# Modulation blocks moved under an input projection, and a Fourier mixer at half its frequencies, in a two-layer diffusion backbone

## Chip, cores and metric

The kernel runs on one core of a Trainium2 chip. The time is device microseconds of one execution; a median of several is given where there are several. Engines are named as in the profile: PE is TensorE (PEld its weight loads), DVE is VectorE, ACT is ScalarE, POOL is GpSimd, SP is SyncE, which issues nearly all loads. A lower time is better.

## What is computed

Two layers over 256 latent and 256 context tokens of width 1024, all in float32. Only the start of the even layer is touched. It makes six modulation vectors of each layer from the conditioning vector by one wide product (1024 to 6144 columns, for the latent condition and the context condition), modulates a normalized input, projects it to 2048 columns, and feeds the first 512 to a Fourier mixer and the rest to an attention of eight heads over a neighbourhood of the grid:

```
def ada_modulation(cond, w_mod, b_mod):
    m = jax.nn.silu(cond) @ w_mod + b_mod
    return jnp.split(m, N_MOD, axis=-1)

def fourier_mix(u):
    b, n, _ = u.shape
    ug = u.astype(jnp.float32).reshape(b, n, FNET_GROUPS, FNET_GROUP_DIM)
    y = jnp.fft.fft2(ug, axes=(1, 3), norm='ortho').real
    return y.reshape(b, n, FNET_WIDTH).astype(u.dtype)
...
    sh1, sc1, g1, sh2, sc2, g2 = ada_modulation(c[:, None, :], mod_w, mod_b)
    csh1, csc1, cg1, csh2, csc2, cg2 = ada_modulation(c_ctx, mod_w, mod_b)
    h = modulate(rms_norm(x, norm_mix), sh1, sc1) @ w_in
    hc = modulate(rms_norm(xc, norm_mix), csh1, csc1) @ w_in
    u, q, k, v = jnp.split(h, cuts, axis=-1)
...
    o_lat = jnp.concatenate([fourier_mix(u), neighbourhood_attention(q, k, v, kc, vc, rpb)], axis=-1)
    x = x + g1 * (o_lat @ w_out)
```

Behind it come the dense SwiGLU of the even layer, the odd layer's grouped-query attention and S5 scan, and eight SwiGLU experts. They take the greater part of the time and stay as they are.

## The kernel before

**Blocks of weights.** Weights come through a ring of three slots (`ring`, `RING`), each of two halves of 1 MB. `EARLY` lists the first 28 loads in the order in which SyncE issues them: 24 modulation blocks of 512 columns (12 of the even, 12 of the odd layer) and four input projection blocks. `EARLY_SLOT` says which slot each takes. SyncE's `load` (L449) waits, before each load, until the last user of that slot has been read by TensorE, so a load behind it in the list waits too.

**Modulation.** `modulation(s)` (L536, matmuls at L547) multiplies one block with the conditioning vectors: 8 matmuls in 4 row groups, added up in one PSUM bank for a group of blocks (0 to 3, 4 to 11, 12 to 23). When a group is complete, VectorE copies the bank (`modulation_row`, L1451), TensorE turns it into columns (`modulation_turn`, L558), and VectorE adds biases and makes coefficients (`modulated`, L1461 to L1469). Group 0 is needed before the projection, group 1 before the second norm, group 2 for the gates behind the attention.

**Projection.** `w_in_even` works on float32 values split into two parts: ScalarE rounds a half block (`split_in`, L1159), VectorE forms the rest in place (L1538), TensorE makes three matmuls of 128x512 for each pair of a token tile and a chunk of 128 rows (L589 for block 0, L605 for blocks 1 to 3). Block 0 goes chunk by chunk over all four tiles, 12 matmuls a chunk; blocks 1 to 3 tile by tile, jobs j = 4 to 15 of 24 matmuls. The slot of a projection block is free only when all its jobs are done, because the rest lies in it. Blocks 4 and 5 of the modulation stand ahead of chunks 3 and 7 of block 0, blocks 6 to 11 behind every second job.

**Turn, Fourier, attention.** `qk_turn_even` transposes queries and keys (L621), with copies by ScalarE and VectorE. `fourier` runs 8 units u (two streams by four channel groups): a product over tokens with cosines and sines (L635, two matmuls of 512 columns), a ScalarE copy (L1196), a product over channels (L644, two matmuls of 256 columns), a VectorE copy into the output (L1580). `attention` runs 16 steps r of two heads and 128 queries each: scores (L658), bias add on VectorE for the latent steps 0 to 7 (L1593), maximum, exponential, scaling, transposes (L673), values (L690). Steps 0 to 7 have 512 keys, 8 to 15 (context) 256. Modulation blocks 12 to 23 stand one each in steps 0 to 11.

**GpSimd** runs one fixed sequence: constants and tables for the odd layer's S5 scan (`table`, L2112 to L2118, each with a store to memory), and between them the bias tables of the eight heads (`head_bias`, L2094, loads at L2078). Steps 2p and 2p+1 need heads 2p and 2p+1. Heads 0 and 1 come after table 7, heads 2 and 3 after table 11, then a table ahead of each of heads 4 to 7. Head 2 waits for the Fourier mixer, whose buffers it reuses:

```
                if h == 2:
                    pool.wait_ge(four_b, 8)
```

## Time and profile before

| | |
|---|---|
| Median of 3 runs | 1917.22 us (1913.81 to 1921.48) |
| Profiled execution: its own time, its span | 1918.17 us, 1916.0 us |
| PE busy, instructions | 1820.9 us (95%), 8938 |
| DVE, ACT, POOL busy | 1262.6, 1002.5, 313.0 us |
| Chain that ended last: PE, DMA | 91%, 4% |
| First projection matmul, start of the output projection | 46.76 us, 267.97 us |

Times in the views are microseconds from the span's start. The span is what lies between the first and the last instruction; the execution's own time holds 2.17 us more. A matmul of float32 operands is recorded as two, so a block of 8 modulation matmuls shows as x16, and four matmuls of a Fourier unit show as x8. An entry in square brackets is the idle time of the engine before the row, and what ended it.

### The profile page before, as it was taken

To read this page: it belongs to the slowest core of one execution; us is meant where nothing else is said; L and a number is where in the kernel's file an instruction comes from. 1 tells how busy PE (TensorE), PEld (TensorE's weight loads), DVE (VectorE), ACT (ScalarE), POOL (GpSimd) and SP (SyncE) were. 2 spreads that over 40 slices of the span, in tenths; PEclk is the share of its full clock that TensorE was granted. 3 is DMA by queue.
4 is the path that set the end of the run, shared out by engine and by line. 5 is a ranking of instruction groups with operands and counts; after the bars stand their busy time and mean duration, and the time that the engine had idled before them with its cause. 6 is when DMAs were issued, how large, how long until landed. Compare 5 with 4: busy or idle time off the path is not lost.

```text
span 1916.0 us, 25182 instructions
## 1 busy us (share of the span) xinstructions
PE 1820.9 (95%) x8938; PEld 1416.2 (74%) x8938; DVE 1262.6 (66%) x1321; ACT 1002.5 (52%) x1088; POOL 313.0 (16%) x584
## 2 busy tenths in 40 slices
PE   3999889999999989797999999999999999999998
PEld 1775444888888876465888888888888888888886
DVE  2433633433333344644998988989889899898997
ACT  3322322422222221363677767777777777776774
POOL 6888821011010224101000000000000000000000
PEclk8999999999999999897999999999999999999999
DMA  9575952032322151502699998999989999998994
GB/s 369 203 280 174 374 211 88 33 121 77 112 86 93 72 201 58 162 4 88 262 368 356 354 374 336 367 351 359 371 345 363 348 357 370 350 358 347 366 366 184
DMA packets 72373, 481.80 MB, mean 251 GB/s; under 512 B 8368, under 2 KB 11568, under 8 KB 17456
## 3 DMA queue, kind: packets, MB, share of 16 engines
q1 hardware_dynamic: 68720, 470.82, 64.7%
q0 software_dynamic: 2448, 7.61, 1.3%
q10 hardware_dynamic: 1136, 2.47, 0.4%
q8 instruction: 41, 0.67, 0.1%
q14 instruction: 28, 0.23, 0.0%
HBM read 473.55 MB, written 7.32 MB: 251 GB/s over the span
## 4 chain that ended last, share of the span: by engine, by line
PE 91%; DMA 4%; DVE 2%; issue 1%; ACT 1%; SPq 0%; POOL 0%; DVEq 0%; ACTq 0%
PE bank L1020 32%; PE bank L1034 16%; PE bank L752 12%; PE bank L722 4%; PE bank L605 3%; PE bank L781 3%; PE bank L769 3%; DMA ring<-in_od_mod 3%; PE bank L818 2%; PE bank L547 2%; PE bank L993 2%; DMA ring<-in_ev_mod 1%; PE bank L1003 1%; PE bank L589 1%; PE bank L571 1%
## 5 line engine op out<-in xcount | busy, mean ns | idle before, releaser
L1772 DVE TENSOR_TENSOR rest<-ring,WR 128x2048 fp32r<-128x2048 f32 x336 | 758.5, 2289 | 79.4 <-ACT WR L1344 78.6
L1344 ACT ACTIVATE WR<-ring 128x2048 fp32r<-128x2048 f32 x336 | 631.6, 1917 | 49.0 <-DMA ring<-in_experts 47.9
L1020 PE MATMUL bank<-WR,xer 128*128 128x512 f32 x1792 | 580.9, 396 | 0.7 <-DVE s5v L1933 0.7
L1020 PEld LDWEIGHTS bank<-WR,xer 128*128 128x128 f32 x1792 | 337.7, 188 | 68.7 <-issue 0.8
L1020 PE MATMUL bank<-rest,xer 128*128 128x512 f32 x896 | 350.5, 391 | 0.0
L1034 PE MATMUL bank<-WR,heTr 128*128 128x512 f32 x896 | 281.9, 392 | 0.0
L752 PE MATMUL bank<-hTr,WR 128*128 128x512 f32 x672 | 207.3, 390 | 0.0
L1034 PEld LDWEIGHTS bank<-WR,heTr 128*128 128x128 f32 x896 | 168.2, 188 | 34.2
L1020 PEld LDWEIGHTS bank<-rest,xer 128*128 128x128 f32 x896 | 169.3, 189 | 32.7
L1034 PE MATMUL bank<-rest,heTr 128*128 128x512 f32 x448 | 174.5, 389 | 0.0
L1624 DVE TENSOR_TENSOR rest<-ring,WR 128x2048 fp32r<-128x2048 f32 (+2 forms) x38 | 80.3, 2116 | 124.5 <-ACT WR L1269 124.3
L2198 POOL CAST gTe<-B 128x256 fp32r x8 | 3.2, 402 | 971.3 <-PE bank L993 971.3
L752 PEld LDWEIGHTS bank<-hTr,WR 128*128 128x128 f32 x672 | 125.8, 188 | 26.0
L752 PE MATMUL bank<-hTr,rest 128*128 128x512 f32 x336 | 130.7, 389 | 0.0
L1365 ACT ACTIVATE sile<-bank 128x256 f32<-128x256 f32 x112 | 43.0, 384 | 161.3 <-PE bank L1020 161.3
L1974 POOL TENSOR_TENSOR X<-X,tmpf 128x512 f32<-128x512 f32 x32 | 52.6, 1672 | 321.5 <-DVE tmpf L1515 321.5
L1034 PEld LDWEIGHTS bank<-rest,heTr 128*128 128x128 f32 x448 | 84.2, 188 | 16.8
L1269 ACT ACTIVATE WR<-ring 128x2048 fp32r<-128x2048 f32 (+2 forms) x38 | 63.9, 1688 | 43.5 <-DMA ring<-in_ffn_up 43.5
L547 PE MATMUL bank<-ring,rows 128*32 128x512 f32 x384 | 52.7, 671 | 35.0 <-DMA ring<-in_ev_mod 23.4
L722 PE MATMUL bank<-ring,B 128*128 128x512 f32 x192 | 83.7, 593 | 0.9 <-issue 0.5
L752 PEld LDWEIGHTS bank<-hTr,rest 128*128 128x128 f32 x336 | 63.1, 188 | 13.1
L1207 ACT ACTIVATE S<-bank,nmax 128x512 f32<-128x512 f32 (+1 forms) x56 | 35.0, 626 | 67.7 <-DVE nmax L1598 33.9
(336 smaller groups left out, 2179.7 us busy)
## 6 DMA issues: line engine op xcount, KB each, us to landing
ring<-in_experts SPq DMA_DIRECT2D x336, 1024.0 KB, 4.8
ring<-in_ev_mod SPq DMA_DIRECT2D x24, 1024.0 KB, 7.4
ring<-in_od_mod SPq DMA_DIRECT2D x24, 1024.0 KB, 8.8
ring<-in_ffn_up SPq DMA_DIRECT2D x22, 1024.0 KB, 6.9
ring<-in_ffn_down SPq DMA_DIRECT2D x12, 768.0 KB, 5.2
ring<-in_ev_in SPq DMA_DIRECT2D x8, 1024.0 KB, 9.8
ring<-in_ev_out SPq DMA_DIRECT2D x4, 1024.0 KB, 9.9
ring<-in_od_out SPq DMA_DIRECT2D x4, 1024.0 KB, 12.9
```

Of the source, the lines that this page charges most:

```text
L547: mm = pe.matmul(o[32 * j:32 * j + 32, :], silc[:, c, at:at + 32], w[:, c, :], start=(s == lo and i == 0), stop=(s == hi - 1 and i == 1))
L605: mm = pe.matmul(bank[4 + j % 4][:, :], h[i], w[k], start=(c == 0 and y == 0), stop=(c == DC - 1 and y == 2))
L722: mm = pe.matmul(bank[3 + b % 4][:, :], oTv[:, c, t * P:(t + 1) * P], w[:, c, :], start=(c == 0), stop=(c == DC - 1))
L752: mm = pe.matmul(bank[2 * m + f][:, :], w[i][:, c, f * P:(f + 1) * P], hTr[:, j, c, :], start=(c == 0 and x == 0), stop=(c == DC - 1 and x ...
L769: mm = pe.matmul(bank[t][:, :], gTr[:, i, c, t * P:(t + 1) * P], both[j][c // ks][:, c % ks, :], start=(c == 0 and x == 0), stop=(c == FG[ ...
L781: mm = pe.matmul(bank[t + 4][:, :], gTr[:, i, c, t * P:(t + 1) * P], w[j][:, k, :], start=(c == 0 and x == 0), stop=(c == FG[q] - 1 and x ...
L1020: mm = pe.matmul(bank[m % 2][:, :], xer[:, i, 4 * kh + k, :], w[j][:, 512 * k:512 * k + 512], start=(kh == 0 and k == 0 and x == 0), stop= ...
L1034: mm = pe.matmul(bank[4 + h][:, :], heTr[:, i, c, :], w[j][:, D * k + 512 * h:D * k + 512 * h + 512], start=(c == 0 and x == 0), stop=(c = ...
L1269: act.activation(part(0, h, n), ring[:, h % HALVES, 0:n], ACT.Copy).then_inc(split_hi, 1)
L1344: act.activation(part(0, h), ring[:, h % HALVES, :], ACT.Copy).then_inc(split_hi, 1)
L1624: dve.tensor_tensor(part(1, h, n), ring[:, h % HALVES, 0:n], part(0, h, n).bitcast(F32), ALU.subtract).then_inc(split_lo, 1)
L1772: dve.tensor_tensor(part(1, h), ring[:, h % HALVES, :], part(0, h).bitcast(F32), ALU.subtract).then_inc(split_lo, 1)
```

## The change

- The 24 modulation blocks are loaded in another order and into other slots, and stand elsewhere in TensorE's program: four ahead of chunks of projection block 0, nine inside or between the jobs of blocks 1 to 3, one in the turn of queries and keys, one in the Fourier mixer, five at attention steps 0, 2, 4, 6 and 8.
- Group 1 is copied at job 9 and turned ahead of job 12; group 2 is copied at step 9 and turned at step 10 (before: 12 and 13).
- The normalized input is turned behind modulation block 1, not block 2.
- ScalarE splits the first half projection block ahead of the wait for the coefficients. The S5 tables (256 KB each) are asked for later, when the second half of modulation block 1 has landed, and the DFT constants (640 KB before) behind the splitting of the modulated input.
- The Fourier mixer makes only frequencies 0 to 128 of the token axis: 258 columns where 512 were, 129 where 256 were, and the two channel products go to two halves of a bank without being added. ScalarE copies the second one, VectorE adds the pair for 129 frequencies and subtracts it, in reverse order, for the other 127.
- Head 2 of the bias waits for `four_o` (VectorE's outputs) where it waited for `four_b`; the projection's fourth bank and the mixer's second output bank are bank 2.

```diff
-LATE = 12
 EARLY = ([("mod", s) for s in range(4)]
-         + [("in", 0), ("mod", 4), ("in", 1), ("mod", 5), ("mod", 6), ("in", 2), ("mod", 7), ("mod", 8),
-            ("in", 3), ("mod", 9), ("mod", 10), ("mod", 12), ("mod", 11)]
-         + [("mod", s) for s in range(13, 24)])
-EARLY_SLOT = [0, 1, 2, 0, 1, 0, 2, 0, 0, 1, 0, 0, 2, 0, 0, 1, 0] + [2, 1] * 5 + [2]
+         + [("in", 0), ("mod", 4), ("mod", 5), ("mod", 6), ("in", 1), ("mod", 7), ("mod", 8), ("mod", 9),
+            ("in", 2), ("mod", 10), ("mod", 11), ("mod", 12), ("mod", 13), ("in", 3)]
+         + [("mod", s) for s in range(14, 24)])
+EARLY_SLOT = [0, 1, 2, 0, 1, 2, 0, 2, 0, 2, 2, 1, 2, 1, 1, 0, 1, 0, 1, 2, 1, 2, 1, 2, 1, 2, 0, 1]
+UNDER_IN = {(0, 2): 4, (0, 3): 5, (0, 5): 6, (0, 7): 7, (5, 2): 8, (5, 7): 9, (7, 4): 10, (8, 7): 11, (9, 5): 12,
+            (10, 2): 13, (12, 0): 14, (13, 4): 15, (15, 0): 16}
+UNDER_TURN = {2: 17}
+UNDER_FOUR = {4: 18}
+UNDER_ATTN = {0: 19, 2: 20, 4: 21, 6: 22, 8: 23}
+ROW_AT = max(UNDER_ATTN) + 1
+IN_BANK = (4, 5, 6, 2)
+ROW_JOB = 9
...
+HALF_F = SEQ // 2 + 1
...
             def w_in_even():
                 for c in range(DC):
-                    if c in (3, 7):
-                        modulation(4 + c // 4)
+                    if (0, c) in UNDER_IN:
+                        modulation(UNDER_IN[0, c])
...
+                    if j == 12:
+                        modulation_turn(1)
...
+                        if (j, c) in UNDER_IN:
+                            modulation(UNDER_IN[j, c])
...
-                    if t % 2 == 1:
-                        modulation(4 + j // 2)
...
                 for u in range(9):
+                    if u in UNDER_FOUR:
+                        modulation(UNDER_FOUR[u])
...
-                            mm = pe.matmul(bank[4 + u % 2][:, :], hn[:, 0, 2 * s + k, g * P:(g + 1) * P],
-                                           dft[:, k * 512:(k + 1) * 512], start=(k == 0), stop=(k == 1))
+                            mm = pe.matmul(bank[4 + u % 2][:, 0:2 * HALF_F], hn[:, 0, 2 * s + k, g * P:(g + 1) * P],
+                                           dft[:, 2 * HALF_F * k:2 * HALF_F * (k + 1)], start=(k == 0), stop=(k == 1))
...
-                            mm = pe.matmul(bank[6 + v % 2][:, 0:SEQ], dft[:, 1024 + k * P:1024 + (k + 1) * P],
-                                           T1[:, v % 2, k * SEQ:(k + 1) * SEQ], start=(k == 0), stop=(k == 1))
+                            mm = pe.matmul(bank[(6, 2)[v % 2]][:, 256 * k:256 * k + HALF_F],
+                                           dft[:, 4 * HALF_F + k * P:4 * HALF_F + (k + 1) * P],
+                                           T1[:, v % 2, HALF_F * k:HALF_F * (k + 1)], start=True, stop=True)
...
                         if steps is EVEN_STEPS:
+                            if r in UNDER_ATTN:
+                                modulation(UNDER_ATTN[r])
                             if r == 0:
                                 pe.wait_ge(four_o, 8)
-                            if r < 24 - LATE:
-                                modulation(LATE + r)
...
             for s in range(4):
                 modulation(s)
-                if s == 2:
+                if s == 1:
                     norm_turn(0)
...
-            act.wait_ge(half_landed[0], 16)
-            act.dma_start(tail[:, 0:512], a["s5b"]).then_inc(s5_raw, 16)
-            act.dma_start(tail[:, 512:1024], a["s5c"]).then_inc(s5_raw, 16)
-            act.dma_start(dft, a["dft"]).then_inc(dft_landed, 16)
...
             squares(0)
+            act.wait_ge(half_landed[3], 16)
+            act.dma_start(tail[:, 0:512], a["s5b"]).then_inc(s5_raw, 16)
+            act.dma_start(tail[:, 512:1024], a["s5c"]).then_inc(s5_raw, 16)
...
+            split_in(0)
             act.wait_ge(coef_ready, 1)
             act.wait_ge(ht_act, 4)
-            split_in(0)
...
+                if u >= 1:
+                    v = u - 1
+                    act.wait_ge(four_b, v + 1)
+                    if v >= 2:
+                        act.wait_ge(four_o, v - 1)
+                    act.activation(TQ[:, v % 2, :], bank[(6, 2)[v % 2]][:, 256:256 + HALF_F], ACT.Copy).then_inc(four_q, 1)
...
-                dve.tensor_copy(oT[:, g, s * SEQ:(s + 1) * SEQ], bank[6 + u % 2][:, 0:SEQ]).then_inc(four_o, 1)
+                dve.wait_ge(four_q, u + 1)
+                y, q, o = bank[(6, 2)[u % 2]], TQ[:, u % 2, :], oT[:, g, s * SEQ:(s + 1) * SEQ]
+                dve.tensor_tensor(o[:, 0:HALF_F], y[:, 0:HALF_F], q, ALU.add)
+                dve.tensor_tensor(o[:, HALF_F:SEQ], y[:, HALF_F - 2:0:-1], q[:, HALF_F - 2:0:-1],
+                                  ALU.subtract).then_inc(four_o, 1)
...
                 if h == 2:
-                    pool.wait_ge(four_b, 8)
+                    pool.wait_ge(four_o, 8)
```

SyncE's queue, from the first loads to the output projection's weights (`ev_mod` and `od_mod` are the modulation blocks of the two layers, `ev_in` the projection; x2 is one load of two halves), before:

```order
L455 DMA ring<-in_ev_mod 128x2048 x8
L455 DMA ring<-in_ev_in 128x2048 x2
L455 DMA ring<-in_ev_mod 128x2048 x2
L455 DMA ring<-in_ev_in 128x2048 x2
L455 DMA ring<-in_ev_mod 128x2048 x4
L455 DMA ring<-in_ev_in 128x2048 x2
L455 DMA ring<-in_ev_mod 128x2048 x4
L455 DMA ring<-in_ev_in 128x2048 x2
L455 DMA ring<-in_ev_mod 128x2048 x4
L455 DMA ring<-in_od_mod 128x2048 x2
L455 DMA ring<-in_ev_mod 128x2048 x2
L455 DMA ring<-in_od_mod 128x2048 x22
```

and after the change, where L455 is L471:

```order
L471 DMA ring<-in_ev_mod 128x2048 x8
L471 DMA ring<-in_ev_in 128x2048 x2
L471 DMA ring<-in_ev_mod 128x2048 x6
L471 DMA ring<-in_ev_in 128x2048 x2
L471 DMA ring<-in_ev_mod 128x2048 x6
L471 DMA ring<-in_ev_in 128x2048 x2
L471 DMA ring<-in_ev_mod 128x2048 x4
L471 DMA ring<-in_od_mod 128x2048 x4
L471 DMA ring<-in_ev_in 128x2048 x2
L471 DMA ring<-in_od_mod 128x2048 x20
```

Three modulation blocks stand between projection blocks 0 and 1, three between 1 and 2 and four between 2 and 3, where one, two and two stood; fifteen came behind the last projection block, now ten do.

TensorE, from the last Fourier products into the attention (32x512 are modulation blocks, HT the scores, cst,S the transposes, 64x128 the values), before:

```order
L644 MATMUL bank<-S 128x256 x4
L658 MATMUL bank<-HT 128x512 x2
L547 MATMUL bank<-ring,rows 32x512 x8
L658 MATMUL bank<-HT 128x512 x2
L547 MATMUL bank<-ring,rows 32x512 x8
L673 MATMUL bank<-cst,S 128x128 x8
L658 MATMUL bank<-HT 128x512 x2
L547 MATMUL bank<-ring,rows 32x512 x8
L690 MATMUL bank<-S,B 64x128 x8
L673 MATMUL bank<-cst,S 128x128 x8
```

and after (L563 is the modulation, L681 the scores, L696 the transposes):

```order
L666 MATMUL bank<-S 128x129 x4
L681 MATMUL bank<-HT 128x512 x2
L563 MATMUL bank<-ring,rows 32x512 x8
L681 MATMUL bank<-HT 128x512 x2
L696 MATMUL bank<-cst,S 128x128 x8
L681 MATMUL bank<-HT 128x512 x2
L563 MATMUL bank<-ring,rows 32x512 x8
L713 MATMUL bank<-S,B 64x128 x8
L696 MATMUL bank<-cst,S 128x128 x8
```

The block of every second step is gone, and the rest of each step stands as it stood.

## Rows read from the trace of the kernel before

**Rows 1.** Chain of waits, first 500 us: start, length (us), what; first its shares.

```profile
by line: PE bank L752 23.0%; PE bank L605 13.3%; PE bank L722 11.0%; DMA ring<-in_od_mod 9.9%; PE bank L547 7.3%; DMA ring<-in_ev_mod 5.0%; PE bank L589 4.9%; PE bank L781 3.3%; PE bank L769 3.3%; PE bank L635 2.8%; PE bank L746 2.2%; PE ba
...
126.53 11.15 PE bank L605 x48
137.68 1.85 PE bank L547 x16
...
183.03 8.92 DMA ring<-in_od_mod
...
234.56 9.55 DMA ring<-in_od_mod
```

**Rows 2.** Windows: stretch, its length, busy time by engine, PE clock, DMA share, GB/s.

```profile
74.80:150.70 75.90, 75.90 (x372) 55.49 (x375) 25.46 (x36) 16.40 (x24) 63.66 (x137) 1.00 0.75 277
...
180.20:220.30 40.10, 29.34 (x228) 12.50 (x224) 29.92 (x55) 15.00 (x36) 36.84 (x50) 0.96 0.94 336
220.30:267.97 47.67, 38.54 (x325) 20.73 (x325) 23.16 (x77) 18.80 (x60) 24.57 (x69) 0.93 0.93 360
```

**Rows 3.** Timeline, start of the program: start, length, engine, line, operation, idle before.

```profile
34.38 0.80 SPq L455 DMA_DIRECT2D ring<-in_ev_in  x2
...
41.62 1.91 ACT L1159 ACTIVATE WR<-ring 128x2048 fp32r<-128x2048 f32 x1 [4.40 <-DVE coef L1469]
...
46.76 0.76 PE L589 MATMUL bank<-WR 128*128 128x512 f32 x1 [6.01 <-DVE mixr L1551]
```

**Rows 4.** Ring loads at L455 in two stretches: issue times, and time to landing.

```profile
L455 SPq DMA_DIRECT2D ring<-in_ev_mod x2: 328/380/432, 58.9 to 59.3; - x2
...
DMA to landing us min/median/max: 4.8/5.8/6.9
...
L455 SPq DMA_DIRECT2D ring<-in_od_mod x2: 432/550/667, 127.4 to 127.9; - x2
...
DMA to landing us min/median/max: 4.7/8.5/12.4
```

**Rows 5.** Timeline of the turn and the Fourier mixer, PE and DVE.

```profile
153.90 1.16 PE L621 MATMUL bank<-cst,B 128*128 128x128 f32 x8 [0.34 <-ACT HT L1190]
...
162.22 1.03 PE L644 MATMUL bank<-S 128*128 128x256 f32 x4
...
164.80 1.03 PE L644 MATMUL bank<-S 128*128 128x256 f32 x4
...
179.72 0.43 DVE L1580 COPY B<-bank 128x256 f32<-128x256 f32 x1 [0.53 <-PE bank L644]
```

**Rows 6.** Timeline of POOL around the bias tables of heads 2 and 7.

```profile
176.07 2.47 POOL L2078 DMA_DIRECT2D B<-in_rpb  x4
179.84 1.27 POOL L2094 TENSOR_TENSOR S<-B,cst 128x512 f32<-128x512 f32 x1 [1.30 <-PE bank L644]
...
218.93 1.26 POOL L2094 TENSOR_TENSOR S<-B,cst 128x512 f32<-128x512 f32 x1 [1.29 <-DMA B<-in_rpb]
```

**Rows 7.** Timeline of the attention behind the last bias, DVE and PE.

```profile
220.30 0.43 DVE L1593 TENSOR_TENSOR bank<-bank,S 128x256 f32<-128x256 f32 x1 [1.15 <-POOL S L2094]
...
225.95 1.13 PE L658 MATMUL bank<-HT 64*128 64x512 f32 x4
...
230.91 0.70 PE L658 MATMUL bank<-HT 64*128 64x256 f32 x4
...
244.24 2.73 PE L547 MATMUL bank<-ring,rows 128*32 128x512 f32 x16 [2.86 <-DMA ring<-in_od_mod]
...
252.60 0.70 PE L658 MATMUL bank<-HT 64*128 64x256 f32 x4
...
255.22 0.70 PE L658 MATMUL bank<-HT 64*128 64x256 f32 x4
...
261.06 0.70 PE L658 MATMUL bank<-HT 64*128 64x256 f32 x4
...
267.97 2.41 PE L722 MATMUL bank<-ring,B 128*128 128x512 f32 x5 [0.42 <-DVE B L1612]
```

More of the change, by code:

```diff
@@ L675, in attention @@
                             mm.then_inc(prob_turned, 1)
-                        if steps is EVEN_STEPS and r == 24 - LATE + 1:
+                        if steps is EVEN_STEPS and r == ROW_AT + 1:
                             modulation_turn(2)
@@ L795, in _ @@
             qk_turn_even()
-            modulation_turn(1)
             fourier()
@@ L1605, in attention @@
                                               None, ALU.mult).then_inc(prob_ready, 1)
-                        if steps is EVEN_STEPS and r == 24 - LATE:
+                        if steps is EVEN_STEPS and r == ROW_AT:
                             modulation_row(2)
```

58 lines of the change are left out of this document (34 added, 24 removed).

## The prediction

> **What bounds the kernel now.** I read three views in this order: the chain of waits, the windows by stage, and then the timelines of SyncE, TensorE, GpSimd and VectorE where the chain waits. The chain of the first 500 us ends on TensorE nearly everywhere, so most of what is removed from TensorE's path is gained. The exception is the even attention: 9.9% of these 500 us, 49.5 us, are loads of the odd layer's modulation weights, in five pieces of which the first and the last are shown [rows 1]. A modulation block itself costs 1.85 us of TensorE and half a projection block 5.6 us (11.15 for 48 matmuls) [rows 1]. The windows say why the loads are late: while the projection runs the queues move 277 GB/s at a share of 0.75, and in the two parts of the attention 336 and 360 GB/s at 0.94 and 0.93 [rows 2]. The weights are asked for too late, since a slot of the ring has to be read first. The change asks for more of them earlier.
>
> The first part of the attention hides a second bound. GpSimd makes the eight bias tables of steps 0 to 7, with tables for the odd layer between them. It starts head 2 when the Fourier mixer ends (179.84) and head 7 at 218.93, having waited only 1.29 us for a load at the end [rows 6]. VectorE adds that last bias at 220.30, after 1.15 us idle, released by GpSimd [rows 7]. So the 40.1 us up to there do not shrink when the loads come early; the 47.67 us behind it can [rows 2].
>
> **The change, part by part.** I set each part against the profiled execution's own clock; F is the end of the last Fourier copy, 179.72 + 0.43 = 180.15 [rows 5].
>
> *Start.* The 640 KB of DFT constants leave the queue ahead of the first four modulation loads. A 1 MB half lands 2.1 us behind the other, issued 0.4 us later, so 2.5 us per MB [rows 4] and 1.5 us here; the S5 tables stay in front. SyncE issues the first projection load when modulation block 3 has landed, at 34.38 [rows 3], now 32.9. Its first half takes 4.8 [rows 4]: 37.7. ScalarE now splits it at once, where it waited 4.40 us for VectorE's coefficients. From that split to the first projection matmul it was 46.76 - 41.62 = 5.1 [rows 3], so 42.8: **-4.0**. The turn of the normalized input behind block 1 moves TensorE work out of the wait for block 3, which makes the coefficients about as early. Bounds: -1.5 if the coefficients are still late, -5.5 if they and the S5 tables cost nothing.
>
> *Projection.* Eight blocks stand inside it or at its end now, thirteen later: 5 x 1.85 = **+9.3**. The turn of the second group moves with its price. Each load has about as long as two block visits leave it. Alone it needs 6.9 us for both halves, and up to 12.4 with four halves in the queue [rows 4]. Block 7 shares its slot with block 6 and comes two chunks of 12 matmuls later, 2 x 2.8 = 5.6 us, so it waits 1.3 to 1.9. Blocks 11 and 13 have 7.7 to 9.5 us with another load in front. I take **+3.0** in all. Bounds: nothing, and +8 where three places see the long value less their cover.
>
> *Turn of queries and keys.* Block 17 stands between pairs of transposes, where TensorE waited 0.34 us for the copies [rows 5]: **+1.5** (0 to 1.9).
>
> *Fourier mixer.* A unit was four records of 128x512 and four of 128x256, one unit every 164.80 - 162.22 = 2.58 us [rows 5]. With 258 and 129 columns it is 1.30 if time goes with columns, and 1.73 if the second, small product keeps its price. I take 1.4, since the weight loads stay as many: 8 x 1.18 = -9.4. Block 18 adds 1.85. Behind the last product stand a new ScalarE copy and a second VectorE instruction, each below the 0.43 us of the old copy [rows 5]: +0.8. Together **-6.8** (-7.6 to -4.1). F becomes 180.15 - 4.0 + 9.3 + 3.0 + 1.5 - 6.8 = 183.2.
>
> *GpSimd.* Head 2 now waits for VectorE's last copy, not the last matmul (+0.3), since the new half copies lie where the bias goes: 183.3 instead of 179.84. It arrived there by itself at 176.07 + 2.47 = 178.5 [rows 6], so 4.8 us of lateness on its side are covered. Its work up to head 7 is unchanged, without the 1.29 us wait, because in these 39 us only four modulation loads are left: the last bias is ready **2.1 us later**, at 222.3. TensorE's blocks of steps 4 and 6 lie inside this wait and cost nothing.
>
> *Attention behind the last bias.* Only block 23, at step 8, is left, and it landed long before. I put it together from steps that waited for no load [rows 7]: from the bias to the scores of step 8 about one step, 230.91 - 225.95 = 5.0; step 8, with its block, another 5.0; step 9 255.22 - 252.60 = 2.6; two steps with the row copy and its turn 261.06 - 255.22 = 5.8; three steps of 2.6; and from the last scores to the output projection 267.97 - 261.06 = 6.9. That is 33.2 instead of 47.7: **-14.5** (-16 to -11).
>
> Behind that nothing is touched. The output projection finds its weights earlier, and GpSimd's rotations for the odd layer end 2 us later than before, against an output projection that begins 12 us earlier; they still end inside the attention.
>
> **Sum.** +2.1 - 14.5 = -12.4 us: the output projection begins at 255.5 instead of 267.97. The profiled execution took 1918.17 us, 0.95 above the median of the three runs; against the median the forecast is 1917.2 - 12.4 = 1904.8, said as **1905 us**.
>
> A rule of the Trainium skill speaks against part of this. What rows show first: a modulation block took 2.73 us after 2.86 us idle, and 1.85 us in a stretch at full clock [rows 7, 1]; the granted clock is 0.96 and 0.93 in the two parts of the attention and 1.00 in the projection [rows 2]. TensorE: Matmul & The Clock Gate (Part 1: The HAM clock gate) says that the array runs at half clock by default, that activity releases it and that idling brings the half clock back. By that rule a TensorE that waits for the last bias would enter step 7 at the low level, and the sum would be some 0.9 us less, 1905.7; by the rows of undisturbed steps it is 1904.8.
>
> **Rivals.**
> *Given back in the projection and on GpSimd.* For it: the windows leave the queues a quarter of their time there [rows 2], and the change puts 5 more blocks of 2 MB, 10 MB, into it; GpSimd's own transfers share those queues. If GpSimd comes to head 2 six us later than its cover allows, or F is that much later by projection waits, the end is 261.5 and the time **1911**. Against it: 10 MB at 2.5 us per MB are 25 us, and a quarter of the 75.9 us window [rows 2] is 19, in a projection that gets 9 us longer.
> *Slower: late loads.* Only three slots exist and a projection load holds one for a whole block. If the blocks that follow one another in one slot (7, 10, 11, 13, 16) each find a load that took 12.4 instead of 6.9 us, TensorE waits 5 x 5.5 = 27 us instead of 3, F moves 24 us and the end lies 12 us behind the old one: **1929**. It decides from 12.4 us of further waits on, when the gain is gone. Against it: in the projection now no chunk waits for a load.
> *GpSimd does not bound.* If it makes its tables faster without VectorE's and the queues' competition, the attention falls back on its own steps: four with a block of 5.0 us and four without it, of 4 by estimate (5.0 less half the block), 36 us up to step 8 instead of 39.1 + 5.0 = 44, and **1897**. Against it: no wait in its rows except the 1.29 us, and the same number of VectorE instructions beside it.
> *The Fourier cut earns nothing.* That is part of the first rival: if GpSimd is late, a shorter mixer only waits.
>
> **How the numbers follow.** A difference below 0.5%, 9.6 us, is about what a measurement of this kernel can tell from no change. The forecast case, gains of 9.6 to 17, gets 0.60; the one with GpSimd not bounding 0.06; gains under 9.6 or small losses 0.27; the slower one 0.07. So faster 0.66, same 0.27, slower 0.07. The bounds of the terms taken together reach from -18 to -4; with 8 in 10 to be held, 1897 to 1914.
>
> **What would show it.** First projection matmul near 42.8; projection waits for modulation loads of some 3 us, block 7 first; F near 183; no load on the chain in the attention; VectorE's last bias add still released by GpSimd, near 222; output projection at 255.5; everything behind as long as before. Wrong: loads on the chain between 45 and 165 us worth more than 10 us, a last bias later than 228, or a stage behind the attention that stretches.

## The result, and the profile after

| | kernel before | changed kernel |
|---|---|---|
| median of 20 runs each, us | 1920.2 (1911.5 to 1925.7) | 1912.3 (1907.4 to 1916.4) |
| ratio, 95% interval | 1 | 0.9963 (0.9953 to 0.9973) |
| span of the profiled execution, us | 1916.0 | 1912.7 |
| end of the Fourier mixer (F) | 180.15 | 185.45 |
| last bias ready (end of head 7) | 220.19 | 224.98 |
| output projection starts | 267.97 | 262.25 |
| its first 16 matmuls | 7.13 | 8.80 |

The change wins 0.37%, some 7 us, which counts as "same" by the 0.5% of the prediction; 12.4 us were forecast. The output projection starts 5.7 us earlier and loses 1.7 us again in its first 16 matmuls. The spans of the two profiled executions lie only 3.3 us apart: the first was 2.0 us faster than its kernel's median and the second 2.3 us slower, and each kernel's own runs spread over 9 to 14 us. So the ratio is the better number for the end, and the trace for the place.

Windows of the changed kernel (as [rows 2]): projection, first part of the attention, and what lies behind the last bias, called the tail from here on.

```profile
77.36:164.15 86.79, 85.22 (x442) 58.27 (x442) 25.06 (x37) 16.41 (x24) 72.39 (x137) 1.00 0.91 336
185.46:225.10 39.64, 29.55 (x222) 13.73 (x220) 30.08 (x55) 15.69 (x37) 37.49 (x50) 0.91 0.70 233
225.10:262.25 37.15, 25.50 (x216) 16.98 (x216) 24.80 (x77) 18.91 (x60) 24.54 (x69) 0.91 0.48 199
```

The loads did move: 336 GB/s in the projection instead of 277, and 233 and 199 in the attention instead of 336 and 360. TensorE's granted clock in the attention fell from 0.96 and 0.93 to 0.91 and 0.91.

Timelines of the start and of the modulation blocks that waited in the projection:

```profile
37.67 1.91 ACT L1180 ACTIVATE WR<-ring 128x2048 fp32r<-128x2048 f32 x1 [10.68 <-DMA ring<-in_ev_in]
...
43.19 0.77 PE L605 MATMUL bank<-WR 128*128 128x512 f32 x1 [4.69 <-DVE mixr L1580]
...
72.49 1.93 PE L563 MATMUL bank<-ring,rows 128*32 128x512 f32 x16 [1.77 <-DMA ring<-in_ev_mod]
111.55 1.92 PE L563 MATMUL bank<-ring,rows 128*32 128x512 f32 x16 [1.31 <-DMA ring<-in_ev_mod]
123.58 1.92 PE L563 MATMUL bank<-ring,rows 128*32 128x512 f32 x16 [0.26 <-DMA ring<-in_od_mod]
```

ScalarE's first split waits for its load and no longer for VectorE [rows 3], and the waits are those of blocks 7, 11 and 13. The chain of waits shows these same loads as 6.91, 8.49 and 9.55 us:

```profile
65.44 6.91 DMA ring<-in_ev_mod
...
102.92 8.49 DMA ring<-in_ev_mod
...
113.89 9.55 DMA ring<-in_od_mod
```

It counts a load's whole flight; TensorE lost 3.3 us by them. The same holds for the 49.5 us of loads that the chain shows in the attention before [rows 1]: TensorE's own waits for blocks there add up to 11.6 us. The place where GpSimd and VectorE hand over (as [rows 5, 6]):

```profile
185.17 0.28 DVE L1613 TENSOR_TENSOR B<-bank,S 128x127 f32<-128x127 f32 x1
...
185.61 1.27 POOL L2128 TENSOR_TENSOR S<-B,cst 128x512 f32<-128x512 f32 x1 [5.74 <-DVE B L1613]
...
223.70 1.28 POOL L2128 TENSOR_TENSOR S<-B,cst 128x512 f32<-128x512 f32 x1
225.09 0.43 DVE L1627 TENSOR_TENSOR bank<-bank,S 128x256 f32<-128x256 f32 x1 [4.46 <-POOL S L2128]
```

GpSimd stood 5.74 us before head 2, needed 39.4 us from there to the end of head 7, and VectorE waited 4.46 us for it. Behind that lies the tail, on TensorE (as [rows 7]); L713 are the values, L696 the transposes, L681 the scores:

```profile
222.66 1.13 PE L681 MATMUL bank<-HT 64*128 64x512 f32 x4
228.12 1.98 PE L713 MATMUL bank<-S,B 128*64 128x128 f32 x16 [4.33 <-ACT S L1246]
230.02 1.79 PE L696 MATMUL bank<-cst,S 128*128 128x128 f32 x8
231.75 0.70 PE L681 MATMUL bank<-HT 64*128 64x256 f32 x4
...
234.24 1.09 PE L713 MATMUL bank<-S,B 128*64 128x128 f32 x16
...
258.42 0.78 PE L713 MATMUL bank<-S,B 128*64 128x128 f32 x8 [1.37 <-DVE B L1646]
259.13 1.11 PE L696 MATMUL bank<-cst,S 128*128 128x128 f32 x4
260.71 1.12 PE L713 MATMUL bank<-S,B 128*64 128x128 f32 x8 [0.47 <-ACT S L1246]
...
262.25 8.80 PE L745 MATMUL bank<-ring,B 128*128 128x512 f32 x16 [0.42 <-DVE B L1646]
```

No load is left here. But after 4.33 us idle the group of 16 value matmuls takes 1.98 us where the same group takes 1.09 us one step later: 1.2 instead of 2.4 GHz. It happens again at the end (a granted clock of 0.50 from 260 to 265 us), and the output projection begins so.

### The profile page after: what moved, and what is told of

The parts are those of the page before. It is cut to its first block, busy times and chain, and to the rows that moved or that the text cites. A ratio compares the mean times of both kernels' runs of the same rounds, so it can differ in the third digit from the quotient of the medians.

```text
span 1912.7 us, 25247 instructions
## 1 busy us (share of the span) xinstructions
PE 1814.9 (95%) x8938; PEld 1413.6 (74%) x8938; DVE 1265.6 (66%) x1329; ACT 1003.7 (52%) x1096; POOL 312.3 (16%) x584
## 4 chain that ended last, share of the span: by engine, by line
PE 90%; DMA 3%; DVE 3%; POOL 2%; issue 1%; ACT 1%; SPq 0%; DVEq 0%; ACTq 0%; POOLq 0%
PE bank L1042 32%; PE bank L1056 16%; PE bank L775 12%; PE bank L745 4%; PE bank L804 3%; PE bank L792 3%; PE bank L625 3%; PE bank L840 2%; DMA ring<-in_ev_mod 2%; PE bank L563 2%; PE bank L1015 2%; PE bank L1025 1%; PE bank L713 1%; PE bank L605 1%; PE bank L696 1%
## 5 line engine op out<-in xcount | busy, mean ns | idle before, releaser
L563 PE MATMUL bank<-ring,rows 128*32 128x512 f32 x384 | 50.7, 648 | 25.1 <-DMA ring<-in_ev_mod 24.8
L745 PEld LDWEIGHTS bank<-ring,B 128*128 128x128 f32 x192 | 36.6, 194 | 45.1 <-issue 44.3
```

Source lines behind the costliest of these rows:

```text
L563: mm = pe.matmul(o[32 * j:32 * j + 32, :], silc[:, c, at:at + 32], w[:, c, :], start=(s == lo and i == 0), stop=(s == hi - 1 and i == 1))
L745: mm = pe.matmul(bank[3 + b % 4][:, :], oTv[:, c, t * P:(t + 1) * P], w[:, c, :], start=(c == 0), stop=(c == DC - 1))
```

## The experiments

Three theories. **1:** TensorE falls to half clock because the blocks that filled its waits are gone. **2:** GpSimd's tables slow VectorE's scale of the probabilities. **3:** steps 0 to 7 are held by GpSimd's biases, a chain that starts at F. Rivals of 3: the loads, or the steps themselves. Every ratio is to the kernel before, run in the same job; "against the changed kernel" is the difference from 0.9963 on 1919 us, uncertain by 3 to 5 us. "Bias to 8" is from the end of head 7 to the scores of step 8, "8 to out" from there to the output projection.

| kernel | ratio (95%) | us against changed | F | head 7 | output | bias to 8 + 8 to out | first 16 |
|---|---|---|---|---|---|---|---|
| changed | 0.9963 (0.9953, 0.9973) | | 185.5 | 225.0 | 262.3 | 6.8 + 30.5 | 8.80 |
| full_fourier | 1.0015 (1.0001, 1.0029) | +10.0 | 194.4 | 233.5 | 272.3 | 6.6 + 32.1 | 7.13 |
| half_fourier_only | 0.9977 (0.9962, 0.9991) | | 169.2 | 222.7 | 267.2 | | 7.13 |
| start_undone | 0.9978 (0.9965, 0.9991) | +2.9 | 187.9 | 227.2 | 266.2 | 6.9 + 32.0 | 7.13 |
| pe_fill | 0.9953 (0.9936, 0.9970) | -1.9 | 184.6 | 224.1 | 260.0 | 5.2 + 30.7 | 7.13 |
| no_rot | 0.9940 (0.9921, 0.9959) | -4.4 | 184.5 | 223.8 | 259.4 | 7.2 + 28.4 | 7.13 |
| fill_no_rot | 0.9946 (0.9928, 0.9964) | -3.3 | 185.1 | 224.8 | 261.6 | 6.4 + 30.4 | 7.13 |
| fill67_no_rot | 0.9953 (0.9935, 0.9971) | -1.9 | 185.1 | 224.3 | 261.5 | 6.2 + 31.0 | 7.13 |
| light_no_rot | 0.9930 (0.9915, 0.9946) | -6.3 | 185.9 | 225.6 | 260.7 | 6.3 + 28.7 | 7.13 |
| bias_first | 0.9905 (0.9881, 0.9928) | -11.1 | 184.9 | 217.6 | 253.2 | | 8.41 |
| bias_first_fill | 0.9914 (0.9897, 0.9931) | -9.4 | 190.8 | 221.0 | 258.5 | | 7.13 |
| bias_first_fill2 | 0.9898 (0.9879, 0.9916) | -12.5 | 182.6 | 215.1 | 251.5 | | 7.13 |
| bias_first_light | 0.9912 (0.9899, 0.9925) | -9.8 | 184.5 | 214.9 | 254.8 | | 7.13 |
| ten_blocks | 0.9938 (0.9920, 0.9957) | -4.8 | 177.7 | 219.5 | 258.4 | | 7.13 |
| ten_bias_first | 0.9923 (0.9904, 0.9941) | -7.7 | 177.1 | 216.5 | 255.4 | | 8.33 |
| act_scale | 0.9955 (0.9939, 0.9972) | -1.5 | 183.1 | 221.3 | 262.8 | 8.1 + 33.3 | 9.72 |
| act_scale_bias_first | 0.9929 (0.9908, 0.9950) | -6.5 | 183.6 | 216.2 | 257.0 | | 9.74 |

### The two halves of the change apart

full_fourier keeps the schedule and takes back the mixer:

```diff
-                            mm = pe.matmul(bank[4 + u % 2][:, 0:2 * HALF_F], hn[:, 0, 2 * s + k, g * P:(g + 1) * P],
-                                           dft[:, 2 * HALF_F * k:2 * HALF_F * (k + 1)], start=(k == 0), stop=(k == 1))
+                            mm = pe.matmul(bank[4 + u % 2][:, :], hn[:, 0, 2 * s + k, g * P:(g + 1) * P],
+                                           dft[:, k * 512:(k + 1) * 512], start=(k == 0), stop=(k == 1))
...
-                    pool.wait_ge(four_o, 8)
+                    pool.wait_ge(four_b, 8)
```

> The changed kernel with the Fourier mixer of before (full frequencies, one copy per unit, wait of GpSimd for the last product only), everything else as changed: the schedule alone. Theory 3 (what releases the tail in the changed kernel is the bias chain of GpSimd, which starts when the Fourier mixer has ended): the mixer takes 21.3 instead of 14.6 us, bias 2 and bias 7 come 6.7 us later (192 and 231.7), and the output projection starts at 269, so that the schedule by itself gains nothing: 6.7 us over the changed kernel, within 2 us of the kernel before. Rival (the bias chain does not bound, the loads or the steps do): less than 3 us over the changed kernel.

half_fourier_only is the kernel before with the opposite edit.

> The kernel before with the half-frequency mixer alone, all 24 blocks where they stood. The mixer ends 6.7 us earlier, at 173.5 instead of 180.2. Theory 3, and the windows of before (GpSimd came to bias 2 only at 179.84, and the tail behind the last bias ran from load to load): bias 2 comes at 179.9 as before, the loads of blocks 16 to 23 keep their times, and the gain is 0 to 1 us: the two halves of the change earn almost nothing apart and 7 us together. Rival (the parts add up): 4 to 7 us under the kernel before.

GpSimd's first attention bias in full_fourier, then in half_fourier_only, with the block of step 3 there:

```profile
194.05 1.26 POOL L2114 TENSOR_TENSOR S<-B,cst 128x512 f32<-128x512 f32 x1 [14.05 <-PE bank L664]
```

```profile
179.25 1.46 POOL L2109 TENSOR_TENSOR S<-B,cst 128x512 f32<-128x512 f32 x1
...
187.81 2.67 PE L550 MATMUL bank<-ring,rows 128*32 128x512 f32 x16 [3.78 <-DMA ring<-in_od_mod]
```

In the changed kernel the mixer counts fully: F 8.9 us later, head 7 8.6, the output projection 10.1, the time 10.0. The expectation of 6.7 had forgotten block 18, which stays inside the longer mixer (21.3 + 1.9). Theory 3 expects that. It does not rule out the steps themselves, since TensorE's attention too starts behind the mixer; the order of GpSimd, below, tells the two apart. In the kernel before the same cut brings F 10.9 us forward, where 6.7 were expected. Yet GpSimd, which comes to head 2 by itself, starts it at 179.25 instead of 179.84, it and the blocks wait for loads, and the output projection starts 0.7 us earlier. The timing gave 4.4 us (1.7 to 7.3), more than the 0 to 1 expected and than the 1.8 us between the two spans; that rest stays open. So the schedule alone costs 2.9 us (0.2 to 5.6), the cut alone gives 4.4, and together they give 7.1. By the traces, where the cut moves the output projection 0.7 us in one schedule and 10.1 us in the other, it frees time that only the earlier loads let the attention use.

### The start undone

The norm is turned behind block 2 again, the small loads and the first split stand where they stood.

```diff
-                if s == 1:
+                if s == 2:
                     norm_turn(0)
```

> The changed kernel with its start as before: norm turned behind block 2, the loads of the state space and Fourier matrices early, the first split behind the norm. The first projection matmul comes at 45.5 to 46.8 instead of 43.2, and everything up to the output projection moves with it, since the end of the Fourier mixer starts the bias chain: 2.5 to 4 us over the changed kernel. Rival (the start is given back before the tail, at the loads of blocks 7, 11 and 13 that the modulation then waits less for: 3.3 us in all): 0 to 1 us over the changed kernel.

Its first projection matmul is at 46.45 and the output projection at 266.15, 3.3 and 3.9 us later. The 2.9 us of the timing are within the 2.5 to 4 us expected: by the trace the start is worth about what it was priced at, and the timing (uncertain by some 3 us) does not speak against it.

### The clock

pe_fill puts matmuls that nobody reads into TensorE's waits; no_rot leaves GpSimd's rotation table out, so that the odd layer's S5 scan gets wrong rotations.

```diff
+                    if steps is EVEN_STEPS and r == 7:
+                        fill(6, 512, 4)
+                    if steps is EVEN_STEPS and r >= ROW_AT + 2:
+                        fill(7, 256, 2)
```

> The changed kernel, with matmuls that nobody reads put on TensorE where it idles in the attention tail: four of 128x512 behind the scores of step 7 (it idled 4.33 us there for the last bias), and two of 128x256 in each step from 11 on (idles of 0.47 to 1.52 us). Theory 1 (in the tail TensorE runs at half clock because it stands idle, now that the blocks have left it): the two groups behind the last bias go from 1.98 and 1.79 us back to about 1.1 each, the last groups from 0.78, 1.11 and 1.12 to 0.66, the first 16 matmuls of the output projection from 8.80 to about 7.1; together 1.6 + 1.0 + 1.7 = 4.3 us, less up to 1 us that the fillers take themselves: 3 to 4 us under the changed kernel. Theory 2 (VectorE's scale operations are stretched by GpSimd's operations of the same time): these stay at 0.7 to 1.1 us, and that part of the tail (about 2 us) is not won. Rival (the clock falls for another reason than idling): the durations stay, and the kernel is as fast as the changed one or up to 1 us slower.

Step 7 on TensorE in pe_fill (L722 values, L705 transposes, L686 scores), and its output projection:

```profile
227.23 1.09 PE L722 MATMUL bank<-S,B 128*64 128x128 f32 x16 [0.71 <-ACT S L1255]
228.25 1.09 PE L705 MATMUL bank<-cst,S 128*128 128x128 f32 x8
229.28 0.70 PE L686 MATMUL bank<-HT 64*128 64x256 f32 x4
...
259.98 7.13 PE L754 MATMUL bank<-ring,B 128*128 128x512 f32 x16 [0.42 <-DVE B L1655]
```

All the groups are back at 1.09 and 0.66, the way to step 8 takes 5.2 instead of 6.8 us and the output projection starts at full clock. Theory 1 holds for step 7; the end of the tail is taken up again below. The part behind step 8 is not shorter, since two fillers make a step 2.9 us long instead of 2.6, and the timing alone could not tell this kernel from the changed one.

### GpSimd's tables

```diff
-                step(pool.memset(rot0[i][:, :, 0:1], 1.0 - i))
-            for m in (1, 2, 4, 8, 16, 32):
-                powers(rot0, m, m, S_PW, r4)
-                if m < 32:
-                    squared(S_PW)
+                step(pool.memset(rot0[i], 1.0 - i))
```

> The changed kernel without the loop that builds GpSimd's rotation table by powers behind the last bias (two memsets of 128x1024 stand in its place, so that the state space part of block 1 gets wrong rotations). Theory 2 (VectorE's scale operations in steps 10 to 15 take 0.70 to 1.14 us where 0.35 is their time, because GpSimd works on tables of 128x256 and 128x512 from 239 to 251 us): all scale operations from step 10 on take 0.35 us, and the output projection starts about 2 us earlier, at 260. Rival (they wait for memory or for something else than GpSimd): durations and start stay. Theory 1 on the clock expects no change of its own: half clock behind the last bias stays (1.98 and 1.79 us).

VectorE's scale group between 224 and 262 us, first the changed kernel and then no_rot:

```profile
L1638 DVE TENSOR_SCALAR S<-S,rinv 128x256 f32<-128x256 f32 x16 | 8.0, 498 | 0.6
```

```profile
L1638 DVE TENSOR_SCALAR S<-S,rinv 128x256 f32<-128x256 f32 x16 | 5.7, 353 | 0.6
```

The same 16 instructions take 0.353 us instead of 0.498, and the part behind step 8 is 28.4 instead of 30.5 us: theory 2 holds. In the kernel before the same tables lay elsewhere: the last of 128x512 ended at 249.45, ahead of the steps from 252.60 on, whose scales all took 0.35 us; in the changed kernel they run from 244.54 to 251.34, inside steps 11 to 13.

What theory 1 had not expected: the first 16 matmuls are back at 7.13 as well. The stretched operations had made TensorE's late waits longer (1.22 and 1.52 us, where most others are 0.74), so the half clock at the end may be their consequence. That is argued and not shown, because full_fourier and start_undone keep the tables and begin the output projection at 7.13 too. There the clock fell earlier in the tail, in steps 10 and 11 and in steps 14 and 15, and had risen before the output projection. From start_undone:

```profile
256.63 1.12 PE L713 MATMUL bank<-S,B 128*64 128x128 f32 x8 [0.60 <-DVE B L1646]
...
266.15 7.13 PE L745 MATMUL bank<-ring,B 128*128 128x512 f32 x16 [0.42 <-DVE B L1646]
```

Their parts behind step 8 are longer in exchange (32.1 and 32.0 instead of 30.5 us). So in all three kernels the clock falls once more in the tail, and the 1.7 us at the output projection depend on where it does; these runs do not show what decides that.

### Both suspects together, three times

The same two edits in one kernel; fill67 has two fillers of 128x512 in steps 6 and 7 alone, light four in step 7 and one of 128x256 in each step from 11 on.

> The changed kernel with both suspects of the tail away: the idle matmuls on TensorE (four behind the scores of step 7, two in each step from 11) and no rotation table on GpSimd (two memsets of 128x1024 in its place, so wrong rotations for the state space part of block 1). If the clock and the stretched scale operations are all that the tail lost against the prediction, the way from the end of bias 7 to the output projection falls from 37.3 us to 33.2 to 34, the undisturbed steps of the prediction. If something else holds it, it stays above 35, near the 35.9 and 35.6 that one alone left. Expected time: 1 to 2 us under the kernel that has no rotation alone.

> The changed kernel without the rotation table (two memsets of 128x1024 in its place, so wrong rotations for the state space part of block 1) and with two idle matmuls of 128x512 on TensorE in each of steps 6 and 7 alone, none in the later steps: the two suspects of the tail taken away again, with fewer idle matmuls than in the run before, where they themselves made each later step 2.9 us long instead of 2.6. If half clock in step 7 and the stretched scale operations are all that the tail lost against the prediction, the way from the end of bias 7 to the output projection is 33.2 to 34.2 us (37.3 in the changed kernel, 35.6 without the rotation table alone). If something else is lost there, it stays at 35 or more.

> The changed kernel without the rotation table (two memsets of 128x1024 in its place, so wrong rotations for the state space part of block 1), with four idle matmuls of 128x512 in step 7 and one of 128x256, about 0.5 us, in each step from 11 on. If half clock and the stretched scale operations are the whole loss of the tail, then from the end of bias 7 to the scores of step 8 it takes 5.2 to 5.5 us, from there to the output projection 28.2 to 28.8, together 33.4 to 34.3, and its first 16 matmuls take 7.1. If a part of the loss is something else, one of the two stretches stays longer at full clock: over 6 us, or over 29.5.

The first two missed: 36.8 and 37.2 us. The fillers lengthened the later steps in the first; in the second TensorE stood idle for 3.6 us behind them, and steps 7, 11 and 12 fell to half clock, the last two without any table of GpSimd beside them. The light one, TensorE behind the last bias:

```profile
226.26 3.70 PE L674 MATMUL bank<-cst 128*128 128x512 f32 x8
229.89 1.10 PE L722 MATMUL bank<-S,B 128*64 128x128 f32 x16
230.92 1.10 PE L705 MATMUL bank<-cst,S 128*128 128x128 f32 x8
231.94 0.70 PE L686 MATMUL bank<-HT 64*128 64x256 f32 x4
```

Its second part is 28.7 us, inside what was expected (28.2 to 28.8), and all at full clock. The first stays at 6.3, since step 6 now ran at half clock (1.61 and 1.97 us) and pushed the fillers behind the bias. So each loss is shown alone, 5.2 and 28.4 us at best, and their sum of 33.6 never in one run.

### The biases first

```diff
-            for k in range(8, 12):
+            for k in range(8, 13):
                 table(k)
-            head_bias(2)
-            head_bias(3)
-            for k in range(12, 16):
-                table(k)
-                head_bias(k - 8)
+            for h in range(2, 6):
+                head_bias(h)
+            table(13)
+            head_bias(6)
+            head_bias(7)
+            table(14)
+            table(15)
```

> The changed kernel with GpSimd's program in another order and no work left out: table 12 ahead of bias 2 (into the 5.74 us that GpSimd waits there for the end of the Fourier mixer), then biases 2 to 5, table 13, biases 6 and 7, and tables 14 and 15 behind them. Theory 3 (the bias chain that starts with the end of the Fourier mixer holds the first eight attention steps): bias 7 ends at 210 to 215 instead of 225, step 6 no longer waits 4.3 us for it, the steps run at some 5 us each, step 8 starts at about 225 instead of 231.7, and with TensorE not idle there its two groups take 1.1 us instead of 1.98 and 1.79. The output projection starts at 254 to 257 instead of 262.25, 5 to 8 us under the changed kernel. Theory 2 takes some of it back: the rotation tables now lie from about 221 to 246 and stretch other scale operations. Rival (steps, not biases, bound the first eight): bias 7 comes early and step 8 still starts past 229.

Two biases of this kernel on GpSimd, the longest scale operation on VectorE, and the output projection:

```profile
198.90 1.27 POOL L2128 TENSOR_TENSOR S<-B,cst 128x512 f32<-128x512 f32 x1 [3.12 <-DMA B<-in_rpb]
...
216.28 1.27 POOL L2128 TENSOR_TENSOR S<-B,cst 128x512 f32<-128x512 f32 x1 [2.06 <-DMA B<-in_rpb]
...
222.98 2.75 DVE L1638 TENSOR_SCALAR S<-S,rinv 128x512 f32<-128x512 f32 x1
...
253.18 8.41 PE L745 MATMUL bank<-ring,B 128*128 128x512 f32 x16 [0.41 <-DVE B L1646]
```

The output projection comes 9.1 us earlier, the time 11.1 us, more than the 5 to 8 expected. Head 7 is later than expected (217.6), as GpSimd now waits for its own bias loads, but VectorE's last wait for a bias is 2.2 us instead of 4.46, and the rotation operations of 128x512 fall behind the last step. The two groups of step 7 were expected at 1.1 us and still ran at half clock (1.30 and 1.97), after 3.42 us idle. F is nearly where it was (184.9), head 7 is 7.4 us earlier and step 8 starts at 224.0 instead of 231.8, where the rival expected a start past 229: the biases held steps 0 to 7, and theory 3 is confirmed. This order, which leaves nothing out, beats both kernels.

Idle matmuls on top of it, in three doses:

> The same order on GpSimd, and two idle matmuls of 128x256 on TensorE in each attention step from 11 on. Theory 1 expects the first 16 matmuls of the output projection at 7.1 us instead of 8.8 and the last attention groups at 0.66, some 2 us under the order alone; its rival expects the two kernels to be equal. If both theories hold this is the fastest of all, 8 to 10 us under the changed kernel, near 0.991 to 0.992 of the kernel before.

> The order of GpSimd with the biases first, and few idle matmuls: two of 128x512 in step 7, one of 128x256 in steps 15, 16 and 17. Theory 1: step 7's groups at 1.1 us instead of 1.30 and 1.97, the first 16 matmuls of the output projection at 7.1 instead of 8.4, the later steps at 2.6 us as without idle matmuls; the last attention matmul of the output projection 2 to 3 us earlier than with the order alone, a difference that the timings can hardly show (about 0.1%). Rival: the clock falls at some other place instead, and nothing is won.

> The order of GpSimd with the biases first, two idle matmuls of 128x512 in step 7 and one of 128x256 in each step from 11 on. Theory 1: the steps from 11 on stay at 2.6 us, step 7's groups take 1.1 us, the first 16 matmuls of the output projection 7.1 instead of 8.4; the last of them ends 2 to 3 us earlier than with the order alone (313.2), near the 310.3 of the run with idle matmuls in steps 7 and 15 to 17. Rival: the idle matmuls take as much as the clock gives, and it ends at 312 or later.

All three begin the output projection at 7.13, and none is told from the order alone by its timing (-9.4, -12.5 and -9.8 us against -11.1). In the first the profiled execution had a block wait longer in the projection, which is the same code in all of these kernels:

```profile
74.08 3.64 PE L563 MATMUL bank<-ring,rows 128*32 128x512 f32 x16 [4.51 <-DMA ring<-in_ev_mod]
```

The waits for loads there were 7.9 us in all, 2.3 in bias_first_fill2. That may be where part of the spread of the runs comes from.

### Fewer blocks in the projection

```diff
-            (10, 2): 13, (12, 0): 14, (13, 4): 15, (15, 0): 16}
-UNDER_TURN = {2: 17}
-UNDER_FOUR = {4: 18}
-UNDER_ATTN = {0: 19, 2: 20, 4: 21, 6: 22, 8: 23}
+            (10, 2): 13}
+UNDER_TURN = {2: 14}
+UNDER_FOUR = {4: 15}
+UNDER_ATTN = {r: 16 + r for r in range(8)}
```

> The changed kernel with ten blocks in the projection instead of thirteen: blocks 14 and 15 in the turn and the Fourier mixer, blocks 16 to 23 one in each of attention steps 0 to 7. Theory 3 (a block in front of the end of the Fourier mixer costs its 1.92 us, a block in a step that waits for its bias costs nothing): the end of the mixer moves from 185.5 to about 179.7, bias 7 from 225 to about 219, the output projection from 262.3 to 256 to 257; 5 to 6 us under the changed kernel. Rival (the loads of eight blocks in attention bind again, as in the kernel before, where their share of the DMA engines was 1.00 to the bias of head 7): attention waits for loads, the output projection is not before 260, and the kernel is within 2 us of the changed one.

> Ten blocks in the projection and the biases first on GpSimd. The mixer ends at about 179.7, before GpSimd has made table 12 (it ended table 11 at 179.9), so bias 2 comes at about 185 and not earlier than with the order alone. Theory 3 then expects bias 7 at 213 to 217 and the output projection within 3 us of the order alone (253.2), with the steps of 5 us and the loads as the next bounds. Rival (the two parts add up): the output projection at 247 to 248 and 5 to 6 us under the order alone.

Two blocks of ten_blocks in the attention:

```profile
204.09 3.23 PE L563 MATMUL bank<-ring,rows 128*32 128x512 f32 x16 [2.87 <-DMA ring<-in_od_mod]
...
219.14 2.42 PE L563 MATMUL bank<-ring,rows 128*32 128x512 f32 x16 [3.45 <-DMA ring<-in_od_mod]
```

F moved 7.8 us, the output projection 3.9: half of it goes to loads that bind again. Both theory and rival were partly right. With the biases first, ten blocks are 2.2 us worse at the output projection than thirteen.

### The scale on ScalarE

```diff
+                        act.activation(prob[:, i % 3, 0:keys], prob[:, i % 3, 0:keys], ACT.Copy,
+                                       scale=rinv[:, i % 4:i % 4 + 1]).then_inc(prob_ready, 1)
...
+                            if steps is EVEN_STEPS:
+                                dve.reciprocal(rinv[:, i % 4:i % 4 + 1], rsum[:, i % 4:i % 4 + 1]).then_inc(rinv_ready, 1)
+                                continue
```

> The changed kernel with the scale of the probabilities in the 16 even attention steps done by ScalarE in place of VectorE (ScalarE is busy 15.7 us of 39.6 there; its copies of the same size take 0.59 and 0.38 us). Theory 2, wider (GpSimd's operations hold up VectorE's scale operations): no operation between the exponential and the transposes takes over 0.75 us any more. Theory 3 (in steps 0 to 7 the bias chain binds and not the steps): bias 7 still ends at 223.5 to 225, so only the part behind step 8 shrinks, from 30.5 to 28 to 29 us, and the output projection starts at 259 to 260.5, 2 to 4 us under the changed kernel. Rival (the held scale operations set steps 0 to 7): the output projection starts before 257. Rival (the extra hop to ScalarE costs as much as the holding): 262 or later.

> The scale on ScalarE, and the biases first on GpSimd. There the steps bind and not the bias chain (theory 3), and in that order without this edit one scale operation took 2.75 us in step 7 and the 16 of 128x512 took 13.2 us where 16 x 0.49 = 7.8 is their time: up to 5 us less until step 8 (224.0), and the later steps at 2.6 us or less. The output projection starts at 247 to 250 instead of 253.2, 3 to 6 us under the order alone, and by the timings 0.987 to 0.989 of the kernel before. Rival (held operations were not on the path, or the hop costs as much): within 2 us of the order alone.

No gain: on ScalarE the scale takes 0.71 us for 128x512 and 0.50 for 128x256, where VectorE undisturbed takes 0.49 and 0.35, and the hop makes a late step 3.1 us instead of 2.6. The rival held in the first order, and in the second the hop cost more than the holding: 257.0 instead of 253.2. GpSimd's way from head 2 to head 7 became 38.0 instead of 39.4 us, and VectorE still waited 5.2 us for the last bias. So in the changed kernel the scale operations that GpSimd holds are not what sets steps 0 to 7. The output projection starts at half clock here as well (9.72 and 9.74), with no scale on VectorE that could be held.

## Why the prediction was wrong

The sign held, and so did the path up to the last bias: the loads left the attention, and GpSimd's biases bound. The size did not: -5.7 us at the output projection instead of -12.4, and 1.7 us given back behind it. Of the missing 6.7 us, some 2.7 lie before the last bias and some 4 behind it.

- **Start**, -4.0 forecast, -3.6 measured (43.19), with the load and the split where they were forecast.
- **Projection**, +12.3 forecast. Up to the turn of queries and keys it is 15.1 us longer, of which 1.0 is the second group's turn that moved in. The waits were 3.3 us against 3.0 and at the blocks named. Nearly all of the other 1.5 us is the price of a block, taken too low (below).
- **Turn and Fourier mixer**: the turn +1.5 forecast and some +1.3 measured, apart from the second group's turn that left it; the mixer -6.8 forecast, -6.7 measured (a unit took 1.32 us and not 1.4, and its block and its end cost that much more). **F** came at 185.45 instead of 183.2.
- **GpSimd**: it bound, as forecast, and its 39.4 us did not shrink. The last bias is 2.7 us later than forecast, 2.3 of them by F.
- **Attention behind the last bias: the step that failed.** -14.5 was put together from steps that ran at full clock and beside no large table in the kernel before. It was -10.5: 37.3 us and not 33.2. From the bias to the scores of step 8 it took 6.8 us (5.0 forecast), step 8 took 4.5 (5.0), step 9 3.1 (2.6), the two steps with the row copy 5.8 (5.8), the next three 9.1 (7.8), and from the last scores to the output projection 7.9 (6.9). 1.6 us are half clock in step 7, shown by pe_fill. 2.1 us are gone when the rotation table is left out, shown by no_rot: the stretched scale operations, and with them the half clock of the last groups (1.0 us).
- **"Behind that nothing is touched"** put two things at nothing. The rotations were weighed only by when they end, and not by the scale operations beside them. And the output projection starts at half clock and loses 1.7 us. It starts at full clock in pe_fill and in no_rot, but also in full_fourier and start_undone, where the clock falls some steps earlier; why it falls there in one kernel and here in the other stays open.

On the price of a block: the chain of the kernel before counts 48 matmuls as 11.15 us behind a block [rows 1], and as 10.88 where none stands in front of them:

```profile
74.80 10.88 PE bank L605 x48
```

So a block costs 1.85 + 0.27 = 2.12 us and not 1.85, and five of them 10.6 instead of 9.3; that is an estimate from these rows.

TensorE: Matmul & The Clock Gate (Part 1: The HAM clock gate), in the Trainium skill, says that idling brings back the half clock. The trace agrees (1.98 after 4.33 us idle, 1.09 a step later). The prediction weighed this at 0.9 us for one step and kept it out of its sum; half clock cost 1.6 us there, 1.0 at the end of the tail and 1.7 in the output projection.

Of the rivals, "given back" named nearly the right end (261.5 against 262.25), but by luck: it put six us on F or on GpSimd, where 2.7 were lost, and the rest was lost behind the last bias, where it looked for nothing. "GpSimd does not bound" falls with bias_first, and "the Fourier cut earns nothing" with full_fourier for this schedule; in the kernel before it is nearly right by the trace (0.7 us), though not by the timing (4.4). Late loads cost 3.3 us of the 27 that the slower rival needed. The sign given for it, loads on the chain worth over 10 us, was badly chosen: the chain shows 25 us of them.

## What to carry to other kernels

When work that fills waits is moved away, price the rest of the stage at the clock that an idle TensorE gets, not at the durations that the fuller stage shows, and look which work of other engines will now lie beside it. Where one engine makes what each step needs, put those products first in its program and all else behind; here that reordering brought the output projection 9.1 us forward, where the whole change had brought 5.7. Two edits that each move another bound are to be priced together: by the timings the parts alone summed to -1.5 us here, and the whole was -7.1.

## What the runs showed of the hardware

A VectorE scale of 128x512 (0.49 us undisturbed) can be held through several GpSimd instructions, not one. From the changed kernel, VectorE and then GpSimd:

```profile
188.90 4.17 DVE L1638 TENSOR_SCALAR S<-S,rinv 128x512 f32<-128x512 f32 x1
...
195.31 0.49 DVE L1638 TENSOR_SCALAR S<-S,rinv 128x512 f32<-128x512 f32 x1
```

```profile
187.17 2.44 POOL L2112 DMA_DIRECT2D B<-in_rpb  x4 [0.30 <-POOL S L2128]
189.62 1.28 POOL L2128 TENSOR_TENSOR S<-B,cst 128x512 f32<-128x512 f32 x1
190.84 0.68 POOL L2146 TENSOR_TENSOR rows<-rows 128x288 f32<-128x288 f32 x1
191.48 0.67 POOL L2147 TENSOR_TENSOR rows<-rows 128x288 f32<-128x288 f32 x1
192.11 0.67 POOL L2148 TENSOR_TENSOR rows<-rows 128x288 f32<-128x288 f32 x1
192.74 0.86 POOL L2149 TENSOR_TENSOR rows<-rows 128x288 f32<-128x288 f32 x1
```

The scale ends while GpSimd's fifth computing instruction runs, which is the one that is longer (0.86 instead of 0.67). It began 0.7 us ahead of the first of them, while GpSimd was still issuing loads; another scale inside such a stretch of issuing (196.25) took its 0.49 us, so what held this one at its start is not shown. The maximum beside it, a reduction that reads its input from PSUM, kept 0.69 us throughout. SBUF — State Buffer (Who interferes with whom), in the Trainium skill, says that VectorE in a mode with two ports, which such a scale can enter, shares a pair of ports with GpSimd; whoever comes first has the pair for a whole instruction, and the other waits. It also says that on this chip a reduction never contends. The trace agrees, except that VectorE waited through four instructions in a row.
